# Forget-gate running sums in a hybrid encoder block: where and how the sums over tiles are formed

### Which function is being tuned?

```python
D_MODEL, SEQ, N_META, N_HEADS, HEAD_DIM, Q_BLOCK = 1024, 2048, 16, 8, 64, 128

def forgetting_attention(q, k, v, f_logit):
    # logit[t,s] = q_t.k_s/sqrt(Dh) + F[t] - F[s], F = cumsum(log sigmoid(f_logit)), s <= t
    F = jnp.cumsum(jax.nn.log_sigmoid(f_logit.astype(jnp.float32)), axis=1)
    ...

def reference(x, meta_tokens, norm1_g, w_in, b_f, w_pool, pool_scale, w_out,
              norm2_g, w_up, conv_w, conv_b, w_down, normf_g):
    h = jnp.concatenate([meta, x], axis=1)
    z = rmsnorm(h, norm1_g[l]) @ w_in[l]
    ...
    f_logit = z[..., o_f:o_p] + b_f[l]
    a = forgetting_attention(q, k, v, f_logit).reshape(B, L, ATTN_WIDTH)
    p = multiscale_pool(u, w_pool[l], pool_scale[l])
    h = h + jnp.concatenate([a, p], axis=-1) @ w_out[l]
    up = causal_dwconv(rmsnorm(h, norm2_g[l]) @ w_up[l], conv_w[l], conv_b[l])
    gate, val = up[..., :D_FF], up[..., D_FF:]
    h = h + (jax.nn.silu(gate) * val) @ w_down[l]
    return rmsnorm(h, normf_g)[:, N_META:]
```

### What was edited?

The sums over tiles move ahead of the matmuls. VectorE makes inclusive running sums of `fz` over the tile axis in four steps that double the reach (1, 2, 4, 8 tiles), each step a copy of the first tiles and an addition over the others, between `fe` and `ftot`. The step of reach 8 gives sums over 16 tiles, all that the ones matmul takes: it reads tiles 0 to 15 and adds them to the columns of tiles 1 to 16 of the triangle product, in the same PSUM columns. Behind the matmuls the copy, the eight scans, one addition and one subtraction are gone; the addition of the bias reads PSUM. TensorE waits for the four steps ahead of the two matmuls, where it waited for `fz`.

```diff
-            nc.vector.tensor_tensor(fz[:, :, :], fz[:, :, :], by_tile("valid"), ALU.mult).then_inc(f_ready, 1)
+            nc.vector.tensor_tensor(fz[:, :, :], fz[:, :, :], by_tile("valid"), ALU.mult).then_inc(f_step, 1)
             keys_out(BLOCKS - 1, 1)
+
+            for x, (src, dst) in enumerate(((fz, fe), (fe, ftot), (ftot, fe), (fe, ftot))):
+                n = 2 ** x
+                dve.wait_ge(f_step, 4 + 2 * x)
+                nc.vector.tensor_copy(dst[:, 0:n, :], src[:, 0:n, :]).then_inc(f_step, 1)
+                nc.vector.tensor_tensor(dst[:, n:TILES, :], src[:, n:TILES, :], src[:, 0:TILES - n, :], ALU.add) \
+                    .then_inc(f_step, 1)
             split_lo(AT["q", 1])
             keys_out(BLOCKS - 1, 2)
             keys_out(BLOCKS - 1, 3)
             split_lo(AT["q", 3])
             project_out(Q_UNIT, q32[0][:, :], slice(Q0, RING), QN)
             dve.wait_ge(f_summed, 1)
-            f_sums = turn_ps[:, 0:2 * TILES * HEADS].rearrange("p (s t h) -> p s t h", s=2, h=HEADS)
-            nc.vector.tensor_copy(ftot[:, :, :], f_sums[:, 1, :, :]).then_inc(f_step, 1)
-            dve.wait_ge(f_step, 4)
-            for h in range(HEADS):
-                nc.vector.tensor_tensor_scan(fe[:, :, h], ftot[:, :, h], ftot[:, :, h], 0.0, ALU.add, ALU.max) \
-                    .then_inc(f_step, 1)
-            dve.wait_ge(f_step, 4 + HEADS)
-            nc.vector.tensor_tensor(gate[:, :, :], f_sums[:, 0, :, :], fe[:, :, :], ALU.add).then_inc(gate_done, 1)
-            dve.wait_ge(gate_done, 1)
-            nc.vector.tensor_tensor(gate[:, :, :], gate[:, :, :], ftot[:, :, :], ALU.subtract).then_inc(gate_done, 1)
-            dve.wait_ge(gate_done, 2)
-            nc.vector.tensor_tensor(gate[:, :, :], gate[:, :, :], by_tile("bias"), ALU.add).then_inc(gate_done, 1)
+            f_sums = turn_ps[:, 0:TILES * HEADS].rearrange("p (t h) -> p t h", h=HEADS)
+            nc.vector.tensor_tensor(gate[:, :, :], f_sums, by_tile("bias"), ALU.add).then_inc(gate_done, 3)
             dve.wait_ge(gate_done, 3)
             dve.wait_ge(f_act, 4)
             nc.vector.tensor_scalar(gate8[:, :, :], gate[:, :, :], 1.0 / SCALE, None, ALU.mult).then_inc(gate_done, 3)
...
-                    pe.wait_ge(f_ready, 1)
+                    pe.wait_ge(f_step, 12)
                     flat = fz[:, :, :].rearrange("p t h -> p (t h)")
+                    sums_before = ftot[:, 0:TILES - 1, :].rearrange("p t h -> p (t h)")
                     nc.tensor.matmul(turn_ps[:, 0:TILES * HEADS], tri[:, :], flat, start=True, stop=True)
-                    nc.tensor.matmul(turn_ps[:, TILES * HEADS:2 * TILES * HEADS], ones[:, :], flat, start=True,
-                                     stop=True).then_inc(f_summed, 1)
+                    nc.tensor.matmul(turn_ps[:, HEADS:TILES * HEADS], ones[:, :], sums_before, start=False,
+                                     stop=True, skip_group_check=True).then_inc(f_summed, 1)
```

More of the change, by code:

```diff
@@ L293, in encoder_block @@
         proj_done, proj_out, v_done, v_out = sem("proj_done"), sem("proj_out"), sem("v_done"), sem("v_out")
-        f_step, f_act, f_ready, f_summed, gate_done = (sem(n) for n in (
-            "f_step", "f_act", "f_ready", "f_summed", "gate_done"))
+        f_step, f_act, f_summed, gate_done = (sem(n) for n in (
+            "f_step", "f_act", "f_summed", "gate_done"))
         q_rows, k_rows, qhi_done, qlo_done = sem("q_rows"), sem("k_rows"), sem("qhi_done"), sem("qlo_done")
```

### Where does the old version spend its time?

How to read it: one execution, slowest core, us unless ns; L and a number is a source line. 1 busy time by engine, 2 the same in 40 slices (tenths; PEclk the granted TensorE clock), 3 DMA queues, 4 the chain that set the end, 5 groups by cost and what they waited for, 6 DMA issues and landing times.

```text
span 611.0 us, 10920 instructions; the slowest of 8 cores (608.7 to 612.3 us)
## 1 busy us (share of the span) xinstructions
PE 563.6 (92%) x4308; PEld 539.8 (88%) x4308; DVE 393.4 (64%) x714; ACT 283.9 (46%) x534; POOL 133.8 (22%) x91
## 2 busy tenths in 40 slices
PE   4699999999999968989998999979999999999983
PEld 3599999999999968878787888979999999999982
DVE  4971332432431278677878773677789888898884
ACT  5624225135132544257767677664243444434324
POOL 4532022022020365295536230000000000000002
PEclk9999999999999998899999999988999999999998
DMA  8520220210400142111311152564556666666602
GB/s 236 190 71 2 70 64 7 70 39 31 138 1 0 46 149 67 41 30 37 104 36 35 36 122 69 173 191 137 147 149 190 176 200 176 185 189 180 173 0 69
DMA packets 22305, 61.51 MB, mean 101 GB/s; under 512 B 1776, under 2 KB 10096, under 8 KB 21616
## 3 DMA queue, kind: packets, MB, share of 16 engines
q1 hardware_dynamic: 22256, 60.83, 34.6%
HBM read 55.54 MB, written 1.05 MB: 93 GB/s over the span
## 4 chain that ended last, share of the span: by engine, by line
PE 53%; DVE 29%; issue 9%; ACT 6%; DMA 2%; SPq 0%; DVEq 0%; ACTq 0%; POOL 0%; POOLq 0%
PE bank L1149 17%; PE bank L1215 16%; PE bank L1298 8%; DVE cv L1100 7%; DVE slot_v_lo L823 5%; DVE slot_k_lo L823 4%; PE bank L1247 3%; DVE cv L1097 3%; PE bank L1288 2%; ACT slot_v_hi L607 2%; PE bank L1289 2%; ACT slot_k_hi L607 2%; DMA x_raw<-in_x 2%; DVE cv L1122 1%; DVE xT_lo L831 1%
## 5 line engine op out<-in xcount | busy, mean ns | idle before, releaser
L670 ACT ACTIVATE prob<-bank,gate 128x258 f32<-128x258 f32 (+2 forms) x136 | 62.3, 469 | 50.5 <-PE bank L1289 36.6
L1298 PE MATMUL bank<-prob,V 128*65 128x258 f32 (+2 forms) x272 | 79.1, 374 | 1.8 <-ACT sums L683 1.8
L1149 PE MATMUL bank<-xT_hi,WK_hi 128*128 128x256 f32 (+1 forms) x256 | 73.6, 287 | 5.9 <-DVE K L862 3.7
L1215 PE MATMUL bank<-WV_hi,xT_hi 128*128 128x260 f32 x272 | 78.2, 288 | 0.0
L1215 PE MATMUL bank<-WV_hi,xT_lo 128*128 128x260 f32 x272 | 77.0, 283 | 0.0
L1215 PE MATMUL bank<-WV_lo,xT_hi 128*128 128x260 f32 x272 | 76.8, 282 | 0.0
L1149 PE MATMUL bank<-xT_lo,WK_hi 128*128 128x256 f32 (+1 forms) x256 | 72.7, 284 | 0.0
L1149 PE MATMUL bank<-xT_hi,WK_lo 128*128 128x256 f32 (+1 forms) x256 | 72.3, 282 | 0.0
L862 DVE TENSOR_TENSOR K<-bank,rstd 128x256 f32<-128x256 f32 (+1 forms) x32 | 13.5, 423 | 70.3 <-PE bank L1149 70.3
L1247 PE MATMUL bank<-Q,K 128*128 128x258 f32 (+2 forms) x136 | 49.0, 362 | 8.6 <-DVE gate L1000 5.4
L464 POOL TENSOR_TENSOR x_sq<-x_sq 128x1024 f32<-128x1024 f32 (+2 forms) x21 | 31.2, 1486 | 112.5 <-ACT x_sq L615 111.4
(11 more groups left out here) (197 smaller groups left out, 1716.2 us busy)
## 6 DMA issues: line engine op xcount, KB each, us to landing
raw_late<-in_w_gate SPq DMA_DIRECT2D x21, 512.0 KB, 3.7
raw_late<-in_w_value SPq DMA_DIRECT2D x21, 512.0 KB, 4.9
raw_late<-in_w_down SPq DMA_DIRECT2D x21, 512.0 KB, 3.6
x_raw<-in_xb SPq DMA_DIRECT2D x7, 1024.0 KB, 5.8
K<-K SPq DMA_DIRECT2D x8, 516.0 KB, 4.3
raw_late<-in_w_out SPq DMA_DIRECT2D x5, 512.0 KB, 6.3
raw_first<-in_w_v SPq DMA_DIRECT2D x4, 520.0 KB, 14.4
raw<-in_w_q SPq DMA_DIRECT2D x4, 512.0 KB, 5.4
```

The costliest lines, as they stand in the source:

```text
L670: nc.scalar.activation(prob[s % PROBS][:, c0:QN], score_ps[s % 3][:, c0:QN], ACT.Exp, scale=SCALE, bias=gate[:, n, h:h + 1]).then_inc(exp_ ...
L1149: mm = nc.tensor.matmul(dst, w.part(a)[:, w0 + k * P:w0 + (k + 1) * P], moving(b, k), start=first and x == 0 and y == 0, stop=last and x = ...
L1215: mm = nc.tensor.matmul(v_ps[v % 4][:, 0:VH], xT.part(a)[:, k, f0:f0 + P], WV.part(c)[:, w0:w0 + VH], start=k == 0 and y == 0, stop=k == K ...
L1298: nc.tensor.matmul(o_ps[h % 2][0:VD, c0:QN], V32[:, n, h, :], prob[s % PROBS][:, c0:QN], start=n == 0, stop=True, skip_group_check=True).t ...
```

### What were the times without the change?

| | |
|---|---|
| time, median of 3 runs | 615.31 us (614.85 to 616.23) |
| profiled execution, slowest of 8 cores | span 611.0 us on the page |
| spans of the 8 cores | 608.7 to 612.3 us |
| PE busy | 563.6 us (92%) |
| DVE busy | 393.4 us (64%) |
| ACT busy | 283.9 us (46%) |
| POOL busy | 133.8 us (22%) |
| chain that ended last, by engine | PE 53%, DVE 29%, issue 9%, ACT 6%, DMA 2% |

### What was expected?

TensorE was taken to bound the stretch: 6.1 (old stop) + 2.5 (low clock) - 3.7 (new stop) - 0.2 (new instructions) = 4.7 us, rounded up to 5, giving 610.3 us, range 607.0 to 613.2.

### Did it help?

About level: a run takes 0.34% less time than it did.

The changed kernel takes 613.43 us (median of 7 runs) against 615.8 us; the ratio is 0.9966, 95% interval 0.9954 to 0.9979. One of the seven runs of each kernel (646.2 and 648.37 us) fell in a slower state and is left out of the ratio. It is faster, but by 2.1 us (by the ratio) where 5 were forecast, and it lies 0.2 us above the forecast range.

A forecast was written before the change was run, and what follows sets the result against it.

The forecast's parts named there:

- The end of the gate work: VectorE behind the matmuls: only an addition (about 0.3) and the scaling (0.23) stay, gate8 ready near 220.2, before about 222.3.
- The four doubling steps ahead of the matmuls: Eight new VectorE instructions, about 1.7 us in all, mostly while TensorE works on keys; charged 0.2 us.
- The hold of the query splits: Head pair 0's query splits meet GpSimd's splits until about 227.4; TensorE stops some 3 to 4 us at the fourth maxima matmul.
- The clock: TensorE's matmuls after the stop run at the lower clock level for about five microseconds, estimated to cost another 2.5 us.
- The old stop: TensorE stands still 6.1 us because the first maxima matmul waits for gate8 from VectorE; counted as gain.
- the most to be had: Upper limit of the gain from TensorE's stop and the matmuls at the low clock: about 8.7 us.
- What follows shifts by as much: Everything behind the changed stretch comes earlier by the summed gain, 4.7 rounded up to 5 us.
- The way to no gain: gate8 misses its gap, held by the split of K until 225, query splits by the next; later stops grow; about 614.5 us.

### Why was the prediction wrong?

**The main cause.** The change was worth only 2.1 us because the time behind the triangle matmul was not the scans' own. Three splits on GpSimd, of K of the first head (4.6 us) and of two weight tiles (2.4 us each), run at that moment, and a VectorE instruction with both inputs in SBUF that meets one of them is held until GpSimd's instruction ends. Before the change they held a scan and the subtraction, or the subtraction and the addition of the bias; after it they hold the low-part splits of the first queries, which stand ahead of the first read of the maxima, and TensorE stops again. With the three splits left out, the changed kernel took 606.45 us and the unchanged one 606.11 us, against 614.36 for the unchanged kernel whole: about 8 us hang on the splits, and without them the change itself is worth nothing that can be measured. The forecast had this hold in its sum. It still came to 5 us because it booked the time at the lower clock as won back in full; that is the step that failed (below).

**The end of the gate work: right.** The forecast had `gate8` ready near 220.2, before TensorE wants it. It was ready at 220.57, and TensorE no longer waited for it.

**The four doubling steps ahead of the matmuls: right in what they cost.** They were charged 0.2 us. Their work on VectorE was put at 1.7 us "by the 0.30 of one pass", which would be 2.4 for eight passes; it took 1.5 us (210.43 to 211.94), as the copies are shorter than a pass, and nearly all of it lay beside TensorE's work. From the first to the last copy-out of K in the last block there are 9.14 us where there were 9.01, so TensorE lost 0.13.

**The hold of the query splits: right, in mechanism and in size.** The forecast said that they would be held until about 227.4 and that TensorE would stop again for 3 to 4 us at the fourth maxima matmul. The pair took 5.4 to 5.9 us in place of 0.88, to 228.1 on the slowest core, and the stop was 3.4 to 4.2 us (mean 3.7).

**The clock: wrong, and the term that failed.** The sum took 2.5 us for the lower clock level as won back in full, while it forecast a new stop of 3.7 us. The clock fell after that stop as well: on each of the 8 cores matmuls followed at 0.215 us again, for 3.2 us in the mean where it had been 4.1. Six matmuls at the low level took 1.29 us and about 0.71 at the high one, so a microsecond there loses about 0.45 us: the change won 0.9 x 0.45 = 0.4 us here, and not 2.5. Even with no stop left it would have been 4.1 x 0.45 = 1.8 us in the mean; the 2.5 fits the slowest core alone (5.8 x 0.45 = 2.6). The stop had to become shorter for the term to be paid: with stops of 1.4 to 2.3 us (only the two weight splits cut) and of 1.2 to 1.7 us (only the split of K left out) the granted clock stayed 1.00 behind them, and with none it did too. The next stop, of 3.0 us, was a warning in the old trace: 7 of the 8 cores ran at the low level after it, and only the slowest, whose rows the forecast used, did not. In the four runs with splits left out that stop was still there, and the low level followed it on 31 of 32 cores.

**The old stop: too large by 0.6 us.** The 6.1 us were the slowest core's; the mean of the 8 cores was 5.5. (6.1 and 2.5 also add up to 8.6, not to the 8.7 that was named as the most to be had.)

**The sum put right.** In means of the cores: stop 5.5 - 3.7 = 1.8 won, low clock behind it 0.4, low clock behind the next stop (2.9 to 1.9 us) another 0.4, doubling steps 0.13 lost, together 2.5. From the last copy-out of K to the last copy-out of pooling input the traces show 39.3 and 36.5 us, 2.8 won; 0.3 of it is not accounted for.

**"What follows shifts by as much": not fully.** Behind that stretch the profiled execution of the changed kernel was 1.4 us longer (357.4 against 356.0). From there to the last exponential of attention it was 125.4 us in both; the difference lies at the start of the MLP (0.8 us) and at the very end (0.5 us), and it goes with the granted clock. On six cores after the change, and on one before it (core 1), the clock stayed at its lower level for 6.8 us in one piece near 410 us, and these seven cores took 41.4 to 41.5 us from the last exponential to the first result of the MLP's convolution, the other nine 40.1 to 40.5. On four cores after the change, and again on core 1 before it, there were another 3.4 us at the lower level near 590 us, and the end behind the last convolution took 18.1 to 18.8 us there against 16.6 to 17.6. Core 0 before and then after, with granted clocks of 0.79 and 0.57:

```profile
411.00:419.00 8.00, 6.08 (x36) 5.93 (x37) 5.96 (x8) 3.48 (x4) 0.00 (x0) 0.79 0.50 169
411.00:419.00 8.00, 6.33 (x28) 6.17 (x29) 4.79 (x6) 3.24 (x4) 0.00 (x0) 0.57 0.55 162
```

In the four runs with some or all of the splits left out, which came there 5 to 8 us earlier than the kernel before, the same part took 355.6 to 356.1 in the mean, and such a long low piece stood there on 5 of 32 cores, so coming early does not lengthen it. Whether it belongs to the change or to that one execution stays open. The last copy-out of K also came 0.5 us later in it, so that its spans gained only 1.0 us in the mean (610.5 to 609.5) and 0.1 on the slowest core; the 2.1 us are those of all runs.

**The way to no gain** that the forecast named had `gate8` itself held by the split of K. It did not happen: on all 8 cores `gate8` was ready 0.12 to 0.24 us before that split began (220.57 and 220.69 on core 0). Whether it would have been held is not shown. The addition left in its path has one input in PSUM, and such an addition took its usual 0.30 us in the middle of the split in the kernel before; the scaling behind it has a single input.

**Which instructions are held.** The query splits, with both inputs in SBUF, took 5.88 us beside GpSimd's splits and 0.88 us when a pair of them overlapped a memset on GpSimd; the reads of the maxima, with one input in PSUM, took their usual 0.49 us beside a split. The Trainium skill, SBUF — State Buffer, section "Who interferes with whom", states that a VectorE instruction with two SBUF inputs contends with a GpSimd instruction that reads SBUF, not with one that only writes it, and that the order of issue decides which of the two is blocked. The traces agree with the first two. On the order they agree for the query splits, which on all 8 cores began 1.5 to 2.0 us behind the split of K and were held; for the scans the start times alone do not tell which were held (see the last section). A chain of short instructions of this kind is then priced by GpSimd's timeline: the one that the change removes took 8.6 us beside the splits and 2.56 us without them.

### What carries over to other kernels?

A slow instruction is not a costly one: 8 scans took 5.29 us on one core and 0.93 on another, so look at what the neighbour engine does in those microseconds before you remove work, and ask which instruction will stand there once it is gone. Look at all cores, as one core is not the chip: the slowest had 2.6 us to win from the clock, the mean of the eight 1.8. If GpSimd is what holds VectorE, the change to look for is in GpSimd's order or in the operands, not in the held instructions. And do not book the low clock as won back when your own forecast leaves a stop of several microseconds in place.

### What did the runs show of the hardware?

The hold goes both ways, and nearly the same order of start ended in two ways. In the kernel before, the first scans began ahead of the split of K on all 8 cores. On three cores (1, 4 and 6) the sixth of the eight scans was then held until about the end of the split: 4.58 to 4.60 us in place of 0.18. Here it is on core 1:

```profile
220.41 4.58 DVE L990 TENSOR_TENSOR_SCAN fe<-ftot 128x17 f32<-128x17 f32 x1
```

On four cores (0, 2, 3 and 7) all eight scans ran through, though the split's record begins among them, as far behind the first scan (0.4 us) as on core 1. There the split took 4.96 to 4.98 us in place of 4.63, and then the subtraction and the addition of the bias were held instead. VectorE and then GpSimd on core 0:

```profile
219.24 0.93 DVE L990 TENSOR_TENSOR_SCAN fe<-ftot 128x17 f32<-128x17 f32 x8
220.20 0.30 DVE L993 TENSOR_TENSOR gate<-bank,fe 128x136 f32<-128x136 f32 x1
220.54 4.24 DVE L995 TENSOR_TENSOR gate<-gate,ftot 128x136 f32<-128x136 f32 x1
224.81 2.37 DVE L997 TENSOR_TENSOR gate<-gate,small 128x136 f32<-128x136 f32 x1
```
```profile
219.65 4.96 POOL L517 TENSOR_TENSOR K<-K 64x2064 fp32r<-64x2064 f32 x1 [2.92 <-ACT K L662]
```

What decides between the two is not shown. The addition at 220.20, with one input in PSUM (`bank`), took its usual 0.30 us in the middle of GpSimd's split. So all 8 cores stopped 4.9 to 6.1 us, whichever instruction was the one held.

A GpSimd memset did not hold a pair of query splits, the second of which began inside it. After the change (core 0), VectorE and GpSimd:

```profile
230.20 0.88 DVE L1005 TENSOR_TENSOR Q<-q,Q 64x258 fp32r<-64x258 f32 x2
```
```profile
230.38 1.81 POOL L510 MEMSET K<- 64x2064 f32 x1
```

Another instruction seems to have been held by a memset, although it has a single input. On all 8 cores of both kernels the first of these rows took 0.82 to 0.84 us and ended about 0.08 us behind the end of the memset, where the other TENSOR_SCALAR of its shape took 0.23. No run takes the memset away, so this is not shown to be the cause. After the change (core 0):

```profile
208.68 0.83 DVE L970 TENSOR_SCALAR fz<-fz 128x136 f32<-128x136 f32 x1 [1.74 <-ACT fe L721]
```
```profile
207.60 1.82 POOL L505 MEMSET Q<- 128x2064 f32 x1
```
